# First projected tile: one weight split on GpSimd, page products after the first block

### What does this kernel compute?

```python
def rms_norm(x, g):
    y = xf * lax.rsqrt(jnp.mean(xf * xf, axis=-1, keepdims=True) + EPS)
    return (y * g.astype(jnp.float32)).astype(x.dtype)

def project(h, pos, w_in):
    z = h @ w_in                      # 1024 -> 1816 columns: q, three k/v pairs, gates, pooling
    ...

past_c = cache_kv_cmp[pt].reshape(past, 2, KV_HEADS, HEAD_DIM)   # pt: page_table of a sample
ck, cv, end_pos = compress_blocks(jnp.concatenate([past_c, kvc_b], axis=0), cmp_pos, w_cmp)
```

### What was edited?

GpSimd makes the low half of the third weight block (k = 2) in two instructions: it scales the raw block in place, then subtracts the high half into f16. VectorE leaves that block out. TensorE's 18 page-table products move from before the first tile's matmuls to between its blocks 0 and 1; VectorE's index products move from ahead of its split of block 1 to ahead of its split of block 3. GpSimd still waits for the index products first, then splits block 2, then waits for the eighth weight block (before: the sixth) and gathers. The load of the eighth block waits for one split, as before.

```diff
+        POOL_IN = (2,)
 ...
-                    sp.wait_ge(in_split, k - IN_SLOTS + 1)
+                    sp.wait_ge(in_split, 1)
 ...
             pool.wait_ge(idx_ready, 4)
-            pool.wait_ge(weight_loaded[5], 16)
+            for n, k in enumerate(POOL_IN):
+                low = w_in[1][:, k, :]
+                raw_k = raw_in[k % IN_SLOTS]
+                pool.wait_ge(in_high, k + 1)
+                step(nc.gpsimd.tensor_scalar(raw_k, raw_k, g_ws[:, k:k + 1], 1.0, ALU.mult, ALU.mult))
+                nc.gpsimd.tensor_tensor(low, raw_k, w_in[0][:, k, :], ALU.subtract).then_inc(in_pooled, 1)
+            pool.wait_ge(weight_loaded[7], 16)
 ...
             for k in range(KD):
                 if k == 1:
                     low(0, 0)
+                if k == 3:
                     indices()
                 if k == 4:
                     invert(1, 1)
+                if k in POOL_IN:
+                    continue
                 dve.wait_ge(in_high, k + 1)
 ...
+            def turn_pages():
+                pe.wait_ge(pt_spread, 1)
+                pe.matmul(bank(7)[:, 32:32 + SB], pt_rep, ident[0:SB, 0:SB], start=True, stop=True)
+                for i in range(NCH):
+                    ins = pe.matmul(bank(7)[:, 40 + i * SB:40 + (i + 1) * SB], pt_rep8[:, i // 4, i % 4, :], ident[0:SB, 0:SB], start=True, stop=True)
+                ins.then_inc(cols_turned, 1)
 ...
                 for k in range(KD):
-                    pe.wait_ge(in_split, k + 1)
+                    if k in POOL_IN:
+                        pe.wait_ge(in_pooled, POOL_IN.index(k) + 1)
+                    else:
+                        pe.wait_ge(in_split, sum(m not in POOL_IN for m in range(k + 1)))
+                    if k == 1:
+                        turn_pages()
 ...
             turn(0, 0)
-            pe.wait_ge(pt_spread, 1)
-            pe.matmul(bank(7)[:, 32:32 + SB], pt_rep, ident[0:SB, 0:SB], start=True, stop=True)
-            for i in range(NCH):
-                ins = pe.matmul(bank(7)[:, 40 + i * SB:40 + (i + 1) * SB], pt_rep8[:, i // 4, i % 4, :], ident[0:SB, 0:SB], start=True, stop=True)
-            ins.then_inc(cols_turned, 1)
```

More of the change, by code:

```diff
@@ L352, in program @@
         stored = sem("stored")
-        pe_due = sem("pe_due")
+        in_pooled = sem("in_pooled")
         act_step, dve_step, pool_step = sem("act_step"), sem("dve_step"), sem("pool_step")
```

### Where does the old version spend its time?

How to read it: one execution, slowest core, us unless ns; L and a number is a source line. 1 busy time by engine, 2 the same in 40 slices (tenths; PEclk the granted TensorE clock), 3 DMA queues, 4 the chain that set the end, 5 groups by cost and what they waited for, 6 DMA issues and landing times.

```text
span 1469.1 us, 29402 instructions
## 1 busy us (share of the span) xinstructions
PE 1374.2 (94%) x11340; PEld 932.1 (63%) x11340; DVE 921.1 (63%) x1584; ACT 678.7 (46%) x1509; POOL 595.7 (41%) x554
## 2 busy tenths in 40 slices
PE   7999997887999879997998999999999999999996
PEld 4555553544444435664445788888888888888885
DVE  5787886785778735666467566656666664343334
ACT  6433315655667636664555444444444443321122
POOL 3234334795667620101373344433344431360424
PEclk9999997978999999998999999999999999999999
DMA  9457555000000066774332123333222236995733
GB/s 353 160 177 261 191 182 212 29 1 1 1 1 2 1 267 240 294 266 120 108 115 86 45 73 87 87 87 87 73 67 66 79 87 176 304 272 173 232 142 122
DMA packets 142713, 195.82 MB, mean 133 GB/s; under 512 B 5164, under 2 KB 121360, under 8 KB 139976
## 3 DMA queue, kind: packets, MB, share of 16 engines
q1 hardware_dynamic: 131039, 127.36, 28.3%
q0 software_dynamic: 11520, 67.11, 12.1%
q10 hardware_dynamic: 56, 0.01, 0.0%
HBM read 168.12 MB, written 30.75 MB: 135 GB/s over the span
## 4 chain that ended last, share of the span: by engine, by line
PE 34%; DVE 11%; ACT 6%; issue 5%; DMA 4%; POOL 2%; DVEq 1%; SPq 1%; ACTq 0%; POOLq 0%
PE psum L1971 24%; DVE arena L2395 3%; PE psum L1948 2%; DMA arena<-in_w_gate 2%; DMA arena<-in_cache_kv_sel,sel_idx 2%; PE psum L1220 2%; PE psum L1232 2%; DVE arena L2436 1%; ACT arena L2160 1%; PE psum L1258 1%; DVE arena L2467 1%; ACT arena L2214 1%; DVE arena L2442 1%; PE psum L1280 1%; ACT arena L2198 1%
## 5 line engine op out<-in xcount | busy, mean ns | idle before, releaser
L1971 PE MATMUL psum<-arena 128*128 128x272 f16 x5544 | 647.4, 279 | 8.1 <-DVE arena L2389 3.8
L1971 PEld LDWEIGHTS psum<-arena 128*128 128x128 f16 x5544 | 537.2, 97 | 117.0 <-ACT arena L2198 5.3
L2395 DVE SCALAR_TENSOR_TENSOR arena<-arena 128x512 f16<-128x512 f32 x154 | 135.6, 911 | 125.1 <-ACT arena L2160 125.1
L2902 PE MATMUL psum<-arena 128*128 128x512 f16 (+1 forms) x768 | 150.9, 354 | 0.0
L1130 POOL TENSOR_TENSOR arena<-arena 128x768 f32<-128x768 f32 (+3 forms) x96 | 131.3, 1382 | 5.0
L2658 POOL DMA_INDIRECT arena<-in_cache_kv_cmp,cmp_idx x64 | 76.9, 1202 | 134.8 <-PE psum L2927 99.0
L999 ACT ACTIVATE arena<-psum,arena 128x384 f32<-128x384 f32 (+3 forms) x192 | 104.6, 552 | 53.3 <-DVE arena L1043 23.0
L2902 PEld LDWEIGHTS psum<-arena 128*128 128x128 f16 x768 | 74.0, 97 | 71.8 <-issue 2.9
L1948 PE MATMUL psum<-arena 128*128 128x512 f16 (+1 forms) x432 | 97.6, 386 | 3.5 <-DVE arena L2340 3.5
L943 PE MATMUL psum<-arena 128*128 128x128 f32 x528 | 90.0, 295 | 9.4 <-POOL arena L1130 9.3
L2524 DVE SCALAR_TENSOR_TENSOR arena<-arena 128x1408 f16<-128x1408 f32 x28 | 59.7, 2139 | 58.8 <-ACT arena L2297 58.8
(11 more groups left out here) (307 smaller groups left out, 1922.6 us busy)
## 6 DMA issues: line engine op xcount, KB each, us to landing
arena<-in_w_down SPq DMA_DIRECT2D x40, 704.0 KB, 8.5
ops_dram<-arena SPq DMA_DIRECT2D x44, 272.0 KB, 2.6
arena<-ops_dram SPq DMA_DIRECT2D x4, 2992.0 KB, 10.9
arena<-in_w_gate SPq DMA_DIRECT2D x22, 512.0 KB, 5.3
arena<-in_w_up SPq DMA_DIRECT2D x22, 512.0 KB, 6.7
arena<-in_x_prompt SPq DMA_DIRECT2D x16, 512.0 KB, 4.6
arena<-in_w_in SPq DMA_DIRECT2D x8, 908.0 KB, 12.0
arena<-in_cache_kv_win SPq DMA_DIRECT2D x8, 512.0 KB, 3.3
```

The costliest lines, as they stand in the source:

```text
L1971: ins = pe.matmul(out[:, 0:TC], w[wp][:, k, :], x[xp][:, k, c * TC:(c + 1) * TC], start=(first and k == 0 and i == 0), stop=(k == n_k - 1 ...
L2395: nc.vector.scalar_tensor_tensor(slots[w][name][1], raw_q[name], WS, slots[w][name][0], ALU.mult, ALU.subtract).then_inc(w_low, 1)
L2902: ins = pe.matmul(dst[:, 0:n], hT[s][xp][:, k, :], w_in[wp][:, k, c0:c0 + n], start=(k == 0 and i == 0), stop=(k == KD - 1 and i == 2))
```

### What were the times without the change?

| what | us |
|---|---|
| median of 3 runs (lowest, highest) | 1466.88 (1464.72, 1470.34) |
| the profiled execution's own time | 1470.94 |
| span of its profile | 1469.1 |
| VectorE's five index products, begin to end | 14.65 to 15.87 |
| VectorE's split of the third block ends, about | 19.9 |
| first gather issued on GpSimd, behind the sixth weight block | 21.25 |
| last split of a weight block ends on VectorE | 31.96 |

### What was expected?

The prediction took TensorE to bound the kernel, busy 21.99 of 22.00 us in the following tiles, so the first tile's delay of some 8 us stays: 1467 + 8 = 1475 us, range 1469.5 to 1480.5 us.

### Did it help?

The edit cost 0.8% of the run time.

The changed kernel takes 1479.59 us (median of 5 runs, 1477.52 to 1482.55) against 1469.81 us before (5 runs, 1464.72 to 1470.34). The ratio is 1.008, 95% interval 1.0061 to 1.0098: slower by 9 to 14 us. The profiled execution took 1480.9 us, its span is 1479.1 us.

A forecast was written before the change was run, and what follows sets the result against it.

The forecast's parts named there:

- the six blocks behind the wait: First tile, TensorE after its wait: six blocks at 2.4 us and the second tile's transposes (1.0 us) end at about 45 us.
- GpSimd's two passes: Third block's low half on GpSimd: scaling 1.8 us and subtraction 4.1 us, some 6 us with hand-over.
- TensorE waits for GpSimd, through the chain page products, index products, split: First tile: TensorE, through with block 1 at about 24.5 us, waits 5 us for the third block's low half.
- The split is ready at about 29.7 us: First tile: GpSimd has the third block's low half at about 29.7 us, where VectorE had it at about 19.9 us.
- The delay is not caught up by the later tiles: Following tiles: TensorE is busy 21.99 of 22.00 us, so the first tile's 8 us delay stays.
- the rival that the later tiles would swallow it: Following tiles paced by gathers and VectorE swallow the delay: 1468 us; no own chance, within 0.5% was given 0.41.
- The later gathers cost nothing: Gathers after GpSimd's split: their later start costs nothing, as eight fit before the second tile needs them.
- The sum: 8 us more: End of the first tile: about 45 us instead of 36.7, some 8 us later, giving 1475 us in all.
- the base: Time of the kernel before, to which the delay was added: 1467 us.

### Why the prediction missed in its size

The main cause of the slower kernel is that TensorE, which ran through its first tile before, waits 6.2 us for GpSimd's low half of the third weight block. GpSimd cannot start until TensorE's small page-table products (now behind block 0) and VectorE's index products (behind those) are done, and its two instructions then take 8.7 us beside VectorE's splits. With nothing changed but GpSimd's split moved ahead of its wait for the index products, it starts 6.5 us earlier and takes 5.6 us, the wait is gone, the first tile is 7.9 us shorter, and the kernel takes 1473.4 us instead of 1479.6, within 0.3% of the kernel before.

The late start is not the whole of it. With the page and index products back in their old places and only the split on GpSimd, GpSimd began at 15.5 us, yet TensorE still waited 4.8 us, because beside VectorE's splits its two instructions lasted 10.6 us. An estimate for the changed kernel: a start at 21.1 us with 5.6 us of work would have been ready at about 26.7 us, so about half of the 6.2 us comes from the late start and half from the splits beside it. No run has the late start without the splits.

The step that failed is a size: the six blocks behind the wait were put at the rate before it, 15.4 us with the transposes, and took 16.9. GpSimd's two passes, put at 6 us, took 8.7, which an earlier start than forecast hid. Point by point:

- *TensorE waits for GpSimd, through the chain page products, index products, split.* Right. The profile after shows 6.22 us of idle ended by GpSimd's subtraction; 5 us had been forecast, as TensorE was through with block 1 at 23.65 us and not at 24.5.
- *The split is ready at about 29.7 us.* It was, at 29.8 us, but by luck: two errors cancel. Block 0 ended 0.8 us earlier than forecast, and the page products were taken at the 3.6 to 3.9 us they had needed before; they took 2.2 us, and the index products ended at 21.0 us instead of 23.5. GpSimd's two passes with the hand-over were taken as 6 us, as if GpSimd were alone; they lasted from 21.1 to 29.8 us, 8.7 us, because GpSimd and VectorE's splits did not run side by side: with VectorE idle for most of the time the two passes took 2.13 and 3.40 us, beside the splits 3.55 and 5.07 us. Nothing in the forecast allowed for that.
- *Six blocks at 2.4 us and the transposes (1.0 us) follow the wait.* This is the term by which the tile's end missed, as the two errors above cancel: 15.4 us forecast, 46.81 - 29.87 = 16.9 us measured. It was assumed that TensorE goes on at the rate it had reached. After the idle wait its granted clock was 0.50, the 1.2 GHz level, until about 34 us. In one run with 27 spare matmuls laid into the wait the clock stayed at 1.00 and the four blocks took 9.38 us instead of 11.47, with the end of GpSimd's split unchanged. The Trainium skill, TensorE: Matmul & The Clock Gate, section "What's actually happening", says that "the default state is throttled, and activity releases the throttle". Behind the wait the trace agrees: 0.50 there, 1.00 with the wait filled.
- *The delay is not caught up by the later tiles.* Right. It is 10.1 us at the end of the first tile and 9.96 us near the end of the program, so the rival that the later tiles would swallow it is out.
- *The later gathers cost nothing.* Right: the first gathered rows are used at 50.86 us without a wait.
- *The sum: 8 us more.* The first tile became 10.5 us longer (36.75 us from VectorE's first split to TensorE's last matmul of the tile, 26.23 before), and the measured ratio of 1.008 means 11.8 us (9 to 14). The direction and the place were right and the size was too small. Of the 4.6 us between the forecast 1475 us and the measured 1479.6, 2.8 are the base, taken as 1467 us from three runs, as the kernel before took 1469.8 us over five.

The parts of the loss are not additive. VectorE making all splits again, with the page products left behind block 0, gives a tile 2.1 us longer than before; the GpSimd split alone, with the old order, 6.4 us; both together 10.5 us. That the first delays the start of the second fits this, but the 2.0 us between their sum and the whole were not taken apart.

### What carries over to other kernels?

When work goes to an engine that was idle, look at what that engine must wait for before it can start: here a wait in its queue that the new work did not need put it behind two other engines, and past the stretch in which VectorE stood idle. Price the new instruction in the stretch where it will run: here GpSimd's passes took 8.7 us beside VectorE's splits and 5.6 us with VectorE idle for most of the time. Where TensorE has run through and will now wait, add to the wait the blocks behind it at the lower clock, here 2.1 us more for four blocks.

### What did the runs show of the hardware?

GpSimd's two instructions and VectorE's splits take turns: only one of them gets on at a time. VectorE's timeline in the kernel after:

```profile
20.91 2.10 DVE L2890 SCALAR_TENSOR_TENSOR arena<-arena 128x1816 f16<-128x1816 f32 x1
...
23.01 3.55 DVE L2890 SCALAR_TENSOR_TENSOR arena<-arena 128x1816 f16<-128x1816 f32 x1
...
26.48 5.25 DVE L2890 SCALAR_TENSOR_TENSOR arena<-arena 128x1816 f16<-128x1816 f32 x1
...
31.65 2.10 DVE L2890 SCALAR_TENSOR_TENSOR arena<-arena 128x1816 f16<-128x1816 f32 x1
```

A split alone takes 2.10 us, but two took 3.55 and 5.25 us. Set beside GpSimd's scaling (21.11 to 24.66 us) and subtraction (24.75 to 29.82 us) the ends follow one another: split 23.01, scaling 24.66, split 26.56, subtraction 29.82, split 31.73 us. The steps between them are 1.65, 1.90, 3.26 and 1.91 us, about what each instruction takes by itself (for GpSimd's 2.13 and 3.40 us with VectorE idle for most of the time; the first 0.48 us of the 2.13 still lay beside a split), so the times are those of two engines of which one works while the other is held, and of GpSimd's 8.7 us some 3.8 are VectorE's. In the kernel with only the split on GpSimd and the old order of the rest, the scaling took 5.49 us, with two splits beside it, not one. The Trainium skill, GPSIMD Engine Reference, section "8. Key points", says that GpSimd shares its interfaces to SBUF with VectorE and contends with VectorE instructions that have two inputs in SBUF, as these splits have. The trace agrees, and here the one stands while the other works.

TensorE's granted clock also fell behind the page products, matmuls of 8 columns with no idle between them: 0.50 from 21.2 to 23.3 us, and block 1 took 3.97 us. GpSimd is not the cause: in the kernel in which VectorE makes all splits and GpSimd does nothing there, the clock is 0.56 from 19.7 to 23.6 us. It goes with the place of the page products. In that stretch all five kernels that have them behind block 0 show 0.56 to 0.69, and the two that have them ahead of block 0, the kernel before and the one with only the split on GpSimd, show 1.00. What in the products brings it was not tested.
